# Routing of a mixture of experts on one core: choices per tile, an early first gather by rank, rows in two fp32r parts

### Which function is being tuned?

```python
h = LN1(alpha*h + mixer(h))
g_sel = argmax(h @ w_group + b_group)                 # one of 4 groups
e_logits = (h @ w_expert_router + b)[group g_sel]     # 8 experts of that group
top_p, top_i = top_k(softmax(e_logits), 2)            # two experts per token
gate = g_gate * top_p / sum(top_p)
y[token] += gate * ((silu(xb @ w1[e]) * (xb @ w3[e])) @ w2[e])   # xb: rows of h sent to expert e
h = LN2(alpha*h + y)
```

### Which lines change?

- Experts are chosen for tile 0 while the last output projection runs, for tiles 1 and 2 as a pair after LN1 of tile 3, and for tile 3 by itself. Ranks are made tile by tile.
- For expert 0 a rank is a slot by itself, so its one-hot (`oh0`) is made from the rank alone, and its gather (64 columns per matmul) goes tile by tile, in PSUM places of its own. Counts, slots, the other one-hots and the gates are worked out behind it.
- Rows for every gather are two fp32r parts instead of three bf16 parts: ScalarE writes the high one, GpSimd the low one with one subtraction. The one-hots are fp32r too.
- The router's matrix has 36 columns instead of 128 zero-filled ones. w2 of expert 1 is loaded into the place of `mg_lo`, w2 of expert 2 into ring buffer 5, and w2 of expert 3, now the last of the early loads, waits for the gather of expert 0 and for the slots. LN1's rows are loaded elsewhere and LN2's rows after the last gather.

```diff
-        parts = at("parts", b1 + 16 * KB, [P, 3, TT, D], BF16)
+        pa_hi = [at(f"pa_hi{t}", b1 + (16 + 4 * t) * KB, [P, D], F32R) for t in range(TT)]
+        pa_lo = [at(f"pa_lo{t}", ..., [P, D], F32R) for t in range(TT)]
-        w2buf = [ring[2], ring[5], at("w2_2", b1, [P, UNIT]), at("w2_3", b2 + 8 * KB, [P, UNIT])]
+        w2buf = [ring[2], at("w2_1", b1, [P, UNIT]), ring[5], at("w2_3", b2 + 8 * KB, [P, UNIT])]
-        oh = at("oh", b3 + 16 * KB, [P, TT, QB * CAP], BF16)
+        oh = at("oh", b3 + 16 * KB, [P, TT, QB * CAP], F32R)
...
             sp.wait_ge(o_mm, 2 * TT)
             load_w13(0, 0, 1)
             load_w2(0, 0)
             load_w13(1, 1, 0)
+            load_w2(1, 1)
+            sp.wait_ge(h1_ok, TT)
             load_w2(2, 2)
-            sp.wait_ge(h1_ok, TT)
-            sp.dma_start(rows[:, 0, :], ln2_g[0].partition_broadcast(P)).then_inc(rows_in[2], 16)
-            sp.dma_start(rows[:, 1, :], ln2_b[0].partition_broadcast(P)).then_inc(rows_in[2], 16)
             sp.wait_ge(r_mm, TT)
+            sp.wait_ge(ga0_mm, 1)
+            sp.wait_ge(dest_ok, 2)
             load_w2(3, 3)
-            sp.wait_ge(part_s, PART_STEPS * TT)
-            load_w2(1, 1)
...
-                whole = hp[t][:].rearrange("p k q -> p (k q)")
-                pst.done(pool.tensor_copy(parts[:, 0, t, :], whole))
-                pst.done(pool.tensor_tensor(parts[:, 1, t, :], whole, parts[:, 0, t, :], ALU.subtract))
-                for c in range(0, D, D // 4):
-                    q = slice(c, c + D // 4)
-                    pst.done(pool.tensor_tensor(rest[:], whole[:, q], parts[:, 0, t, q], ALU.subtract))
-                    pst.done(pool.tensor_tensor(parts[:, 2, t, q], rest[:], parts[:, 1, t, q], ALU.subtract))
+                pool.wait_ge(pa_h, t + 1)
+                pool.tensor_tensor(pa_lo[t][:].rearrange("p (k q) -> p k q", k=KT),
+                                   h[:, t, :].rearrange("p (q k) -> p k q", k=KT),
+                                   pa_hi[t][:].rearrange("p (k q) -> p k q", k=KT).bitcast(F32),
+                                   ALU.subtract).then_inc(pa_l, 1)
...
+            def first_slots(t):
+                st.done(dve.scalar_tensor_tensor(out=key[:, t:t + 1], in0=ps[:, 6 + t % 2, P + t // 2 * E:P + t // 2 * E + 1],
+                                                 scalar=1.0, in1=ehot[:, t, 0:1], op0=ALU.add, op1=ALU.mult))
+                dve.tensor_scalar(oh0[:, t, :], io[:, 1:CAP + 1], key[:, t:t + 1], None, ALU.is_equal).then_inc(oh0_ok, 1)
...
             for t in range(TT):
+                add_out(t, 0)
+                if t == TT - 1:
+                    logits(0)
+                    choose(0)
+                add_out(t, 1)
...
+            logits(1)
+            logits(2)
+            choose_pair(slice(1, 3))
+            dve.wait_ge(eh_ok, 3)
+            dve.wait_ge(rank_mm, 3)
+            for t in range(TT - 1):
+                first_slots(t)
+            logits(3)
+            chosen = choose(3)
+            dve.wait_ge(eh_ok, TT)
+            dve.wait_ge(rank_mm, TT)
+            first_slots(TT - 1)
...
-                    mm = pe.matmul(ps[:, 6 + t % 2, 0:P], h1T[:, k, :], wr[:, k, :],
+                    mm = pe.matmul(ps[:, 6 + t % 2, 0:NR], h1T[:, k, :], wr[:, k, :],
                                    start=(k == 0), stop=(k == KT - 1))
...
+            def gather_first(t, dk):
+                pe.wait_ge(oh0_ok, t + 1)
+                pe.wait_ge(pa_l, t + 1)
+                for c, part in enumerate((pa_hi, pa_lo)):
+                    mm = pe.matmul(first_place(dk), part[t][:, dk * P:(dk + 1) * P], oh0[:, t, :],
+                                   start=(t == 0 and c == 0), stop=(t == TT - 1 and c == 1))
+                return mm
...
             def gather_part(dk, t, cols):
-                for c in range(3):
+                for c, part in enumerate((pa_hi, pa_lo)):
                     mm = pe.matmul(ps[:, dk // 2, (dk % 2) * 256 + cols.start:(dk % 2) * 256 + cols.stop],
-                                   parts[:, c, t, dk * P:(dk + 1) * P], oh[:, t, cols],
-                                   start=(t == 0 and c == 0), stop=(t == TT - 1 and c == 2))
+                                   part[t][:, dk * P:(dk + 1) * P], oh[:, t, cols],
+                                   start=(t == 0 and c == 0), stop=(t == TT - 1 and c == 1))
```

More of the change, by code:

```diff
@@ L145, in build @@
         ys_lo = at("ys_lo", b2 + 8 * KB, [P, PAIRS, S], F32R)
-        wr = at("wr", b2 + 8 * KB, [P, KT, P])
+        wr = at("wr", b2 + 8 * KB, [P, KT, NR])
+        hot = [at(f"hot{c}", b2 + 9 * KB + 512 * (c + 1), [P, TT, E]) for c in range(2)]
+        ehot = at("ehot", b2 + 10 * KB + 512, [P, TT, E], BF16)
+        oh0 = at("oh0", b2 + 11 * KB, [P, TT, CAP], F32R)
         h1T = at("h1T", b2 + 12 * KB, [P, KT, P])
@@ L152, in build @@
         wout = at("wout", b3, [P, KT, D])
-        w2buf = [ring[2], ring[5], at("w2_2", b1, [P, UNIT]), at("w2_3", b2 + 8 * KB, [P, UNIT])]
+        w2buf = [ring[2], at("w2_1", b1, [P, UNIT]), ring[5], at("w2_3", b2 + 8 * KB, [P, UNIT])]
         xg = at("xg", b3 + 8 * KB, [P, KT, QB * CAP])
-        oh = at("oh", b3 + 16 * KB, [P, TT, QB * CAP], BF16)
-        hp = [at(f"hp{t}", r[5] + 4 * KB * t, [P, KT, P]) for t in range(TT)]
-        silu = at("silu", b3 + 18 * KB, [P, 2 * P])
-        hm = at("hm", b3 + 19 * KB, [P, 2 * P])
+        oh = at("oh", b3 + 16 * KB, [P, TT, QB * CAP], F32R)
+        silu = at("silu", b3 + 26 * KB, [P, 2 * P])
+        hm = at("hm", b3 + 21 * KB, [P, 2 * P])
         hmT = at("hmT", b3 + 20 * KB, [P, 2, P])
         ysb = at("ysb", b3 + 22 * KB, [P, 2, S])
-        rt = [at(f"rt{n}", b3 + 26 * KB + 512 * n, [P, TT, E]) for n in range(8)]
+        rt = [at(f"rt{n}", b3 + 28 * KB + 512 * n, [P, TT, E]) for n in range(4)]
         ovc = at("ovc", b3 + 30 * KB, [P, MAXOV, E])
-        cnt8 = at("cnt8", b3 + 18 * KB, [P, E, 8])
-        ehot = at("ehot", b3 + 19 * KB, [P, TT, E], BF16)
+        cnt8 = at("cnt8", b3 + 27 * KB, [P, E, 8])
         b4 = b3 + 32 * KB
@@ L170, in build @@
         ys_hi = at("ys_hi", b4, [P, PAIRS, S], F32R)
+        rows1 = at("rows1", r[5], [P, 2, D])
+        pa_lo = [at(f"pa_lo{t}", b2 + 4 * KB * t if t < 2 else b4 + 4 * KB * (t - 2), [P, D], F32R) for t in range(TT)]
         cur = b4 + 8 * KB
@@ L230, in build, with first_place @@
         ps = ctx.enter_context(nc.psum_tensor("ps", [P, 8, S], F32))
+        def first_place(dk):
+            bank, col = FIRST_PLACE[dk]
+            return ps[:, bank, col:col + CAP]
         fdram = nc.dram_tensor("forget_sums", (NH, S), F32, kind="Internal").ap()
@@ L318, in build @@
         lg_ok = sem("lg_ok")
-        part_s = sem("part_s")
-        wr_ok = sem("wr_ok")
-        hp_ok = sem("hp_ok")
+        pa_h = sem("pa_h")
+        pa_l = sem("pa_l")
+        dest_ok = sem("dest_ok")
         gx = sem("gx")
@@ L454, in _ @@
             sp.wait_ge(up_mm, KT)
[L455 to L458, removed]
             sp.dma_start(wr[:, :, 0:NG], w_group[0].rearrange("(k p) c -> p k c", p=P)).then_inc(wr_in, 16)
             sp.dma_start(wr[:, :, NG:NR], w_expert_router[0].rearrange("(k p) c -> p k c", p=P)).then_inc(wr_in, 16)
+            sp.dma_start(rows1[:, 0, :], ln1_g[0].partition_broadcast(P)).then_inc(rows_in[1], 16)
+            sp.dma_start(rows1[:, 1, :], ln1_b[0].partition_broadcast(P)).then_inc(rows_in[1], 16)
+            load_w13(0, 0, 0)
             sp.wait_ge(o_mm, 2 * TT)
@@ L501, in _ @@
                 sp.nop()
+            sp.wait_ge(ga_mm, groups)
+            sp.dma_start(rows2[:, 0, :], ln2_g[0].partition_broadcast(P)).then_inc(rows_in[2], 16)
+            sp.dma_start(rows2[:, 1, :], ln2_b[0].partition_broadcast(P)).then_inc(rows_in[2], 16)
             sp.wait_ge(slots_ok, 1)
@@ L612, in _ @@
                 pool.wait_ge(fin_v, t + 1)
-                pool.tensor_tensor(h[:, t, :], h[:, t, :], rows[:, 1, :], ALU.add).then_inc(fin_p, 1)
+                pool.tensor_tensor(h[:, t, :], h[:, t, :], rows2[:, 1, :], ALU.add).then_inc(fin_p, 1)
         @block.scalar
@@ L851, in expert_group @@
                             act.sem_inc(y_out[q % 2], 32)
-            xg_copy(ga0_mm, 1, slice(0, CAP), xg0_a)
+            act.wait_ge(ga0_mm, 1)
+            for dk in (0, 1, 4, 5):
+                act.activation(xg[:, dk, 0:CAP], first_place(dk), ACT.Copy).then_inc(xg0_a, 1)
             act.wait_ge(many_ok, 2)
@@ L1061, in _, with at_row, row, wide @@
             merged_lo(KT - 1)
+            dve.wait_ge(rows_in[1], 32)
+            dve.wait_ge(rb_in, 32)
+            def at_row(n, t):
+                return r4[:, n, t:t + 1]
+            def row(n, ts=slice(0, TT)):
+                return r4[:, n, ts]
+            def wide(ap, n):
+                return ap.unsqueeze(2).to_broadcast([P, ap.shape[1], n])
             def logits(t):
@@ L1065, in logits @@
```

(151 more changed lines are left out.)

79 lines of the change are left out of this document (27 added, 52 removed).

### What did one profiled run look like?

One profiled execution on the slowest core, in us unless ns is written; L12 is line 12 of the kernel. 1 busy time (PEld: TensorE's weight loads), 2 busy tenths in 40 slices (PEclk: granted clock), 3 DMA queues, 4 the chain that ended last, 5 costly groups with the idle time before them and its releaser, 6 DMA issues.

```text
span 946.9 us, 14922 instructions
## 1 busy us (share of the span) xinstructions
PE 885.9 (94%) x5770; PEld 581.6 (61%) x5770; DVE 384.1 (41%) x807; ACT 220.7 (23%) x420; POOL 185.6 (20%) x130
## 2 busy tenths in 40 slices
PE   4999999999999999982999999999999999999996
PEld 3677777777777558871666655565555545555542
DVE  6366776676556597567212002020200202003206
ACT  5234524444333442121101001010100100001121
POOL 6423334334233340177000000000000000000031
PEclk9999999999999999996999999999999999999998
DMA  8343327332262422129799999999999999999983
GB/s 246 97 149 99 85 82 241 91 82 60 82 244 95 177 90 96 45 102 427 273 384 396 408 427 428 430 427 431 427 429 428 429 428 428 430 427 429 424 308 140
DMA packets 71505, 258.57 MB, mean 273 GB/s; under 512 B 9576, under 2 KB 50552, under 8 KB 59040
## 3 DMA queue, kind: packets, MB, share of 16 engines
q1 hardware_dynamic: 66256, 248.84, 66.6%
q10 hardware_dynamic: 3936, 5.05, 1.5%
q0 software_dynamic: 1280, 4.23, 1.3%
HBM read 250.95 MB, written 15.68 MB: 282 GB/s over the span
## 4 chain that ended last, share of the span: by engine, by line
PE 74%; DMA 19%; DVE 5%; issue 1%; ACT 1%; DVEq 0%; ACTq 0%
DMA ring<-in_w_dram 19%; PE ps L1603 17%; PE ps L1328 7%; PE ps L1330 7%; PE ps L1329 7%; PE ps L1644 7%; PE ps L1564 6%; PE ps L1420 3%; PE ps L1383 3%; PE ps L1392 2%; PE ps L1477 2%; PE ps L1478 2%; PE ps L1479 2%; PE ps L1403 2%; PE ps L1676 1%; DVE stats L881 1%
## 5 line engine op out<-in xcount | busy, mean ns | idle before, releaser
L1603 PE MATMUL ps<-ring,xg 128*64 128x256 f32 x2048 | 240.4, 389 | 11.9 <-DMA ring<-in_w_dram 11.1
L1603 PEld LDWEIGHTS ps<-ring,xg 128*64 128x64 f32 x2048 | 143.1, 134 | 116.2 <-DMA ring<-in_w_dram 24.1
L1237 DVE TENSOR_TENSOR hm<-silu,ps 128x256 f32<-128x256 f32 x32 | 13.5, 421 | 338.4 <-PE ps L1603 338.4
L1564 PE MATMUL ps<-oh,parts 128*128 128x256 bf16 (+2 forms) x960 | 95.9, 256 | 6.9 <-DVE oh L1171 6.9
L608 POOL DMA_INDIRECT yg<-y_by_slot,destu x8 | 7.7, 957 | 469.7 <-SPq L506 467.6
L1564 PEld LDWEIGHTS ps<-oh,parts 128*128 128x128 bf16 x960 | 77.3, 101 | 25.1 <-issue 18.4
L839 ACT ACTIVATE ysb<-ps 128x512 f32<-128x512 f32 x32 | 19.1, 597 | 261.4 <-PE ps L1644 261.4
L575 POOL TENSOR_TENSOR w_lo<-w_raw,w_hi 128x1024 fp32r<-128x1024 f32 x21 | 55.1, 2623 | 113.7 <-ACT w_hi L631 113.7
L1328 PE MATMUL ps<-hT_hi,w_lo 128*128 128x512 f32 x176 | 70.3, 400 | 0.0
L1329 PE MATMUL ps<-hT_lo,w_hi 128*128 128x512 f32 x176 | 68.6, 390 | 0.0
L1330 PE MATMUL ps<-hT_hi,w_hi 128*128 128x512 f32 x176 | 68.6, 390 | 0.0
(11 more groups left out here) (249 smaller groups left out, 1238.5 us busy)
## 6 DMA issues: line engine op xcount, KB each, us to landing
ring<-in_w_dram SPq DMA_DIRECT2D x80, 2048.0 KB, 19.6
w<-in_w_dram SPq DMA_DIRECT2D x16, 2048.0 KB, 22.6
w_raw<-in_w_in_dram SPq DMA_DIRECT2D x24, 512.0 KB, 3.8
g_raw<-in_w_in_dram SPq DMA_DIRECT2D x16, 512.0 KB, 3.8
wout<-in_w_out_dram SPq DMA_DIRECT2D x1, 4096.0 KB, 12.8
y_by_slot<-ysb ACTq DMA_DIRECT2D x62, 64.0 KB, 6.7
h<-in_x_dram SPq DMA_DIRECT2D x4, 512.0 KB, 5.1
negf<-forget_sums SPq DMA_DIRECT2D x8, 256.0 KB, 4.2
```

The lines of the kernel that those rows point to most:

```text
L1564: mm = pe.matmul(ps[:, dk // 2, (dk % 2) * 256 + cols.start:(dk % 2) * 256 + cols.stop], parts[:, c, t, dk * P:(dk + 1) * P], oh[:, t, col ...
L1603: mm = pe.matmul(ps[64 * half:64 * half + 64, 4 + c, 0:256], xg[:, k, q * CAP:(q + 1) * CAP], cols[:, k, half], start=(k == 0), stop=(k == ...
```

### How fast was the old version?

| what | value |
|---|---|
| time, median of 3 (lowest to highest) | 950.2 us (949.19 to 950.9) |
| time of the profiled execution, and its span | 948.7 us, 946.9 us |
| PE, DVE, ACT, POOL busy share of the span | 94%, 41%, 23%, 20% |
| chain that ended last, by engine | PE 74%, DMA 19%, DVE 5% |
| last output projection matmul; LN1 of the last tile done | about 418.7; 425.8 us |
| router product of the last tile done | about 429.8 us |
| w2 product of expert 1 (on the chain of waits) | 483.00 to 486.65 us |
| DMA rate, 520 to 780 us | 412 to 433 GB/s |
| first piece of the chain that is a weight load | 664.74 us, 24.93 us long |

### What did the forecast say?

Weight loads saturating the DMA queues were taken to bound the kernel behind the first experts, so only starting them earlier gains time. 11 us earlier start less 4.0 and 1.5 given back made 5.5 us: 944.5 us, range 938.5 to 950.5.

### What happened to the run time?

Change in run time: +1.0%.

The changed kernel takes 959.7 us (median of 4, 957.7 to 962.8) beside 949.7 us of the kernel before in the same runs: ratio 1.0105, 95% interval [1.0087, 1.0122]. It is slower by about 10 us, where 5.5 us less was forecast, and lies above the forecast range of 938.5 to 950.5 us. The profiled execution took 957.95 us, its span is 956.2 us, 9.3 us longer than before.

A forecast was written before the change was run, and what follows sets the result against it.

The forecast's parts named there:

- The measure: Whole kernel: weight loads saturate the DMA queues to the end, so what counts is how far expert 1's w2 product moves.
- the early matmuls: First gather, expert 0: most of its matmuls run ahead of the last tile; no time was counted for them.
- Price per matmul: Gathers behind experts 0 and 1: fp32r parts load like float32 weights, 0.11 us each; bf16 took 0.03 and 0.06.
- Earlier start of expert 0: Last logits to expert 0's first matmul: expert 0 starts near 443 us, 11 earlier.
- The steps from the logits of the pair to expert 0: Before expert 0: pair 5 us, one-hots 1.3, last tile's choice 3.5, rank and one-hot 1.5, 28 matmuls 3, copies 1.
- The 28 matmuls behind the last choice: End of expert 0's gather: the remaining 28 matmuls take 3 us.
- The choice of the pair: Before expert 0: choosing experts for the pair of tiles takes about 5 us.
- Given back behind expert 0: Gathers behind experts 0 and 1: about 7 us each instead of 2.97 and 5.53; 4.0 and 1.5 us lost.
- The way to the other side: Two gathers: narrow fp32r at quarter rate, loads paid twice, 7 and 6 us more, time 956 us; slower overall 0.13.

### Why was the prediction wrong?

**The measure was right.** The prediction said that the time follows the moment at which expert 1's w2 product is done, since the weight loads fill the queues from there to the end. That moment moved by 9.5 us in the profile (486.65 to 496.1 us), the span by 9.3 us, and in both kernels and the four variants that were run the end came 459 to 460 us behind it. The sum of what stands before that moment was wrong, above all the price of the gathers' matmuls, taken at the full clock, and the early matmuls, taken as free.

**The main cause of the slowdown is the fp32r form of the row parts in matmuls of 64 and 128 columns.** With two bf16 parts in the same places, number and order the kernel took 937.8 us instead of 959.7, that is 1.4% less than the kernel before instead of 1.05% more. (It keeps less of the rows' precision, so it shows the cause and is no replacement.) The form acts in two ways:

- *Price per matmul, foreseen.* The prediction took 0.11 us for an fp32r matmul at 64 as at 128 columns, from the transposes' float32 weight loads. At the full clock 128 columns took 7.31 us for 64 matmuls, 0.114 each, and 192 columns 0.115: the columns are free, the weight load is the price. The bf16 gathers took 0.031 (64 columns) and 0.058 (128). A 64-column fp32r matmul also costs 0.11 at the full clock: so far apart are their starts in the first 4 us of the gather behind expert 0. At the low clock they are 0.21 to 0.22 apart.
- *The clock, missed.* The prediction priced the fp32r matmuls at 0.11 us, which holds at 2.4 GHz, and had no term for the clock. In the gather behind expert 0, 64-column fp32r matmuls without a gap, the clock fell from 1.00 to 0.50 at 464 us. In the first gather it was at 0.50 from the start, as in the kernel before, but stayed there through all 14.1 us, and into expert 0's products. With the same matmuls streaming 256 and 192 columns, all but 64 of them thrown away, it came back at 444 us and stayed, and the kernel took 950.5 us, 9.2 less. So the part of the low clock that wider matmuls take away is worth 9.2 us, nearly all of the loss against the kernel before: without it the kernel is not to be told from the kernel before (ratio 0.9995 [0.9983, 1.0007]). Why the chip lowers the clock in a stream without gaps stays open; the runs show only that the columns per matmul made the difference here. The clock had also fallen earlier than before, at 424 us in the router's 36-column products; that did not decide the outcome, since with 108 columns there the clock held until near 434 us and the one run took 957.3 us.

**Earlier start of expert 0: 11 us forecast, 2.6 measured** (451.57 instead of 454.16 us). The steps from the logits of the pair to expert 0 were summed to 15.3 us and took 26.5; against 443 us they began 2.6 us sooner than this sum implies, which hid part of the miss. Three terms were too small. The 28 matmuls behind the last choice took 6.2 us, not 3, at the low clock. The 36 before it, counted as hidden, took 7.86 us and VectorE stood idle for 4.12 us until the last tile's rank behind them was made, which had been counted as free; with bf16 parts, where these matmuls are short, that wait was 0.41 us. The choice of the pair took 9.6 us, not 5, because two of VectorE's operations took 2.2 and 2.8 us while GpSimd's subtraction ran; with that subtraction in eight pieces none took over 0.51 us and the kernel took 957.6 us, 2.2 less by the medians. With bf16 parts, expert 0 started 10.4 us earlier than before, counted from the end of the output projection, although the pair's waits and the low clock (0.50 until 448 us) were there too. So the forecast of 11 us was met only where the matmuls are so cheap that they stand in nobody's way, and in part by luck, since the pair's term was too small there as well.

**Given back behind expert 0: 5.5 us forecast, 12.1 measured.** The gather behind expert 0 went from 2.9 to 9.9 us (7 forecast), its w1 and w3 products from 7.5 to 8.8 and its w2 product from 3.65 to 5.45 (no change forecast), and the gather behind expert 1 from 5.5 to 7.3 (7 forecast). But for 0.3 us of the last and some 0.3 us of short waits, all that exceeds the forecast lies in pieces in which the clock was at 0.50 for a part or the whole of the time. It adds up: 12.1 given back less 2.0 of earlier start (from the end of the output projection) is 10.1 us.

**The way to the other side that the prediction named did not happen.** It was an fp32r matmul that runs at a quarter of its rate when narrow. The 128-column one took 0.114 us; at a quarter of the rate of the 512-column one (0.23 us) it would have taken 0.23. The outcome lies near the 956 us that it gave (its own 7 and 6 us on top of 944.5 make 957.5), for another reason: TensorE, expert 0's own products included, ran in part at half its clock.

The weight-load price agrees with the Trainium skill, page "TensorE: Matmul & The Clock Gate", section "Weight-path perf modes — Fast Weight Load (FWL) and DoubleRow": there the fast load applies to a full set of 128 weights whose type is not FP32. The runs show 0.03 us for a bf16 and 0.11 for an fp32r matmul at 64 columns; that fp32r weights count as FP32 in this is concluded from these two numbers.

The waits of VectorE agree with the Trainium skill, page "SBUF — State Buffer", section "Who interferes with whom": VectorE and GpSimd share one pair of ports under an exclusive lock, and a VectorE instruction with two inputs in SBUF contends with a GpSimd instruction that reads SBUF. An 8-element operation of VectorE with two such inputs took 2.17 us and ended with GpSimd's instruction; a reduction of one operand issued within the same GpSimd instruction took 0.16.

### What carries over to other kernels?

Price a gather by its weight load before its columns: two fp32r parts in place of three bf16 parts save a third of the matmuls and still cost more at 64 and 128 columns, where a matmul streams for less time than its load takes (here 0.11 us a matmul against 0.03 and 0.06 in bf16), and win at 256 columns (0.95 against 1.31 us for one block of the gather). Read the granted clock beside PE's busy time in the very stretch, since a TensorE that was busy all the time, here with 64-column fp32r matmuls, lost its clock, and what stood behind ran at half rate until it came back. When work is moved ahead of a wait in an engine's fixed order, check that it is done when the wait ends: here VectorE waited 4.12 us for the last rank behind 36 early matmuls, and 0.41 us where these were bf16.

### What did the runs show of the hardware that was not expected?

- The granted clock fell from 1.00 to 0.50 in the midst of gapless work, 64-column fp32r matmuls (464 us); with 192 columns it stayed at 1.00 through the same gather. It also fell as the router's 36-column float32 matmuls ran between short waits (424 us); with 108 columns it held until an idle stretch, near 434 us.
- Columns were free up to 192: 64 fp32r matmuls took 7.31 us with 128 columns and 7.34 us with 192.
- A VectorE operation with two operands in SBUF, of 8 elements, was stretched to 2.2 us by a running GpSimd subtraction, and GpSimd's own instruction took 3.79 instead of 2.85 us where VectorE's long addition (1.22 us, two operands in SBUF) was in flight as it began.
